# Moving one chunk pair of the cross-attention's memory values ahead of the mixer's output product

**Profiler page.** The page is one execution under the profiler, slowest core; times in us unless marked ns, Lnnn a source line. Parts: engine busy times, 40 slices in busy tenths (PEclk is TensorE's granted clock), DMA queues, the critical chain, the costliest instruction groups (busy, mean ns, idle before and its releaser), DMA issues. The chain is left out here.

```text
span 3680.8 us, 55968 instructions
## 1 busy us (share of the span) xinstructions
PE 3566.2 (97%) x22572; PEld 3258.7 (89%) x22572; DVE 2295.2 (62%) x3902; ACT 1473.8 (40%) x2191; POOL 960.2 (26%) x795
## 2 busy tenths in 40 slices
PE   8999999999999998999999999999999999999998
PEld 8988999998887688888668876899999999999998
DVE  7445465545754546555686444469988886677775
ACT  7254453223635435222475433333333443333333
POOL 4010022112401013111114000058956662111110
PEclk9999999999999999999999999999999999999999
DMA  4211233222221133222221222347869999999884
GB/s 153 70 46 59 75 115 98 92 92 86 70 70 58 52 109 120 93 97 92 80 79 49 75 93 75 96 150 260 258 197 262 294 285 338 314 308 309 306 308 137
DMA packets 293616, 544.69 MB, mean 148 GB/s; under 512 B 138288, under 2 KB 187568, under 8 KB 292976
## 3 DMA queue, kind: packets, MB, share of 16 engines
q1 hardware_dynamic: 185248, 394.34, 32.7%
q0 software_dynamic: 27648, 100.68, 8.2%
q10 hardware_dynamic: 80464, 46.10, 4.2%
HBM read 483.67 MB, written 56.62 MB: 147 GB/s over the span
## 5 line engine op out<-in xcount | busy, mean ns | idle before, releaser
L314 PE MATMUL PSM<-UX,PARTS 128*128 128x264 f32 (+3 forms) x2976 | 1017.0, 342 | 33.5 <-POOL PARTS L289 6.8
L272 ACT ACTIVATE PARTS<-RAW 128x1024 fp32r<-128x1024 f32 x612 | 645.3, 1056 | 953.0 <-PE PSM L316 486.8
L315 PE MATMUL PSM<-UX,PARTS 128*128 128x264 f32 (+3 forms) x2976 | 1001.3, 336 | 0.0
L316 PE MATMUL PSM<-UX,PARTS 128*128 128x264 f32 (+3 forms) x2976 | 1000.2, 336 | 0.0
L282 DVE TENSOR_TENSOR PARTS<-RAW,PARTS 128x1024 fp32r<-128x1024 f32 x549 | 694.2, 1270 | 487.8 <-ACT PARTS L272 487.6
L314 PEld LDWEIGHTS PSM<-UX,PARTS 128*128 128x128 f32 x2976 | 562.6, 189 | 91.0 <-issue 15.7
L315 PEld LDWEIGHTS PSM<-UX,PARTS 128*128 128x128 f32 x2976 | 562.5, 189 | 35.3 <-issue 1.9
L316 PEld LDWEIGHTS PSM<-UX,PARTS 128*128 128x128 f32 x2976 | 561.4, 189 | 35.0
L3102 PE MATMUL PSM<-AC,PARTS 128*128 128x416 f32 x1024 | 359.9, 351 | 2.2 <-DVE AC L3399 2.2
L3103 PE MATMUL PSM<-AC,PARTS 128*128 128x416 f32 x1024 | 359.1, 351 | 0.0
L3104 PE MATMUL PSM<-AC,PARTS 128*128 128x416 f32 x1024 | 359.1, 351 | 0.0
(11 more groups left out here) (510 smaller groups left out, 5858.6 us busy)
## 6 DMA issues: line engine op xcount, KB each, us to landing
RAW<-w_ff_dram SPq DMA_DIRECT2D x128, 512.0 KB, 3.2
RAW<-peer_u_dram SPq DMA_DIRECT2D x128, 512.0 KB, 4.4
RAW<-peer_v_dram SPq DMA_DIRECT2D x128, 512.0 KB, 5.1
RAW<-w_in_dram SPq DMA_DIRECT2D x116, 512.0 KB, 3.3
acts_dram<-MQ ACTq DMA_DIRECT2D x128, 208.0 KB, 4.4
MQ<-acts_dram SPq DMA_DIRECT2D x128, 208.0 KB, 3.9
MQ<-gates_dram SPq DMA_DIRECT2D x128, 208.0 KB, 4.8
RAW<-w_mix_o_dram SPq DMA_DIRECT2D x32, 512.0 KB, 3.5
```

What stands on the lines that cost most here:

```text
L272: e.activation(p[:, 0:1024], self.raw.of(i), ACT.Copy).then_inc(S.sem, S.tick("w", i))
L314: e.matmul(dst, wh[k], xh_[k][:, lo:hi], start=(k == 0), stop=False, skip_group_check=True)
L315: e.matmul(dst, wh[k], xl_[k][:, lo:hi], start=False, stop=False, skip_group_check=True)
L316: m = e.matmul(dst, wl[k], xh_[k][:, lo:hi], start=False, stop=(k == kk - 1), skip_group_check=True)
```

**Old kernel.**

- time, median of 3: 3680.57 us (3678.10 to 3683.18)
- the profiled execution's own time: 3682.65 us
- its span: 3680.8 us
- TensorE (PE) busy: 3566.2 us, 97%
- VectorE (DVE) busy: 2295.2 us, 62%
- ScalarE (ACT) busy: 1473.8 us, 40%
- GpSimd (POOL) busy: 960.2 us, 26%

**Reference program.**

```python
def hybrid_mixer(h, w_in, ..., w_out):
    ...
    o = gated_delta_rule(q, k, v, g, beta)
    o = rmsnorm(o, gdn_norm_w) * jax.nn.silu(z)
    y_gdn = o.reshape(bsz, s, GDN_VD)
    ...
    return jnp.concatenate([y_gdn, y_lru], axis=-1) @ w_out

def memory_cross_attention(h, mem_n, wq, wkv, wo):
    q = (h @ wq).reshape(bsz, s, XA_HEADS, XA_DH)
    kv = (mem_n @ wkv).reshape(bsz, m, 2, XA_HEADS, XA_DH)
    k, v = kv[:, :, 0], kv[:, :, 1]
    scores = jnp.einsum('bshd,bmhd->bhsm', q, k) * (XA_DH ** -0.5)
    p = jax.nn.softmax(scores, axis=-1)
    o = jnp.einsum('bhsm,bmhd->bshd', p, v).reshape(bsz, s, XA_HEADS * XA_DH)
    return o @ wo

# second_block
x = x + hybrid_mixer(rmsnorm(x, norm_mix_w), ...)
x = x + memory_cross_attention(rmsnorm(x, norm_xattn_w), rmsnorm(mem, norm_mem_w), ...)
```

**Patch.** The first pair of value chunks is computed after the last memory-key fills and ahead of the output product. The second pair takes the place where the first stood, ahead of the norm's sums; behind the sums two pairs are left where there were three. The weight stream is reordered to match: two value chunks, the four `og` chunks, then the other six value chunks. The places where ScalarE and VectorE prepare chunks are renumbered, and the copy of a value tile no longer prepares chunks itself.

```diff
         stream("xk", [A["xattn_wk_2"][c] for c in range(8)])
+        stream("xv", [A["xattn_wv_2"][c] for c in range(2)])
         stream("og", [A["w_out_g"][c] for c in range(4)])
-        stream("xv", [A["xattn_wv_2"][c] for c in range(8)])
+        stream("xv2", [A["xattn_wv_2"][c] for c in range(2, 8)])
         stream("xq", [A["xattn_wq_2"][c] for c in range(8)])
...
+        def xv_at(c):
+            return first["xv2"] + 2 * c - 2 if c else first["xv"]
+
+        def values_pe(e, c):
+            i = xv_at(c)
+            (wh, wl), (wh2, wl2) = W.both(i, 256), W.both(i + 1, 256)
+            for j in range(2):
+                xs = [[m[:, 128 * j:128 * j + 128] for m in mm] for mm in (memh, meml)]
+                tile_pe(e, ("xv", c, j), i + 1, xs, (wh + wh2, wl + wl2), 256, last=(j == 1))
+            W.parts.give(T, i)
+
+        def value_dve(e, c, j):
+            e.wait_ge(T.sem, T.at("xv", c, j))
+            e.tensor_copy(Vv[:, j, 256 * c:256 * c + 256], PSM[:, ps.of("xv", c, j), 0:256]).then_inc(
+                V.sem, V.tick("xv", c, j))
+            ps.give(V, "xv", c, j)
+
         def mxo_pe(e):
             fills_pe(e, LAST[0])
             onorm_pe(e, 1)
             fills_pe(e, *LAST[1:])
+            values_pe(e, 0)
             for o in range(8):
...
             yh_act(e, 1)
+            W.act(e, iG + 2)
             for o in range(8):
                 W.act(e, iG + o // 2 + 3)
...
             yl_dve(e, 1)
+            W.dve(e, iG + 2)
+            for j in range(2):
+                value_dve(e, 0, j)
             for o in range(8):
                 W.dve(e, iG + o // 2 + 3)
...
         def xa_pe(e):
-            def values(c):
...
-            values(0)
+            values_pe(e, 1)
             norm_pe(e, "xq", T2, sqX)
-            for c in range(1, 4):
-                values(c)
+            for c in range(2, 4):
+                values_pe(e, c)
...
-            W.act(e, first["xv"] + 5)
+            W.act(e, first["xv2"] + 3)
             rstd_act(e, "xq", T2, rsX_, 1.0 / D, "ss", 7)
-            halves_act(e, "xq", utX, T2, lambda k: W.act(e, first["xv"] + {2: 6, 4: 7}.get(k, 0)))
-            W.act(e, first["xv"] + 9)
+            halves_act(e, "xq", utX, T2, lambda k: W.act(e, first["xv2"] + {2: 4, 4: 5}.get(k, 0)))
+            W.act(e, first["xv2"] + 7)
...
         def xa_dve(e):
-            def value(c, j):
-                W.dve(e, first["xv"] + 2 * c + 3)
...
             def between(k):
                 if k == 4:
-                    value(1, 0)
-                    W.dve(e, first["xv"] + 6)
+                    value_dve(e, 2, 0)
+                    W.dve(e, first["xv2"] + 4)
                 if k == 6:
-                    value(1, 1)
-                    W.dve(e, first["xv"] + 7)
-
-            value(0, 0)
-            value(0, 1)
-            W.dve(e, first["xv"] + 5)
+                    value_dve(e, 2, 1)
+                    W.dve(e, first["xv2"] + 5)
+
+            W.dve(e, first["xv2"] + 3)
+            for j in range(2):
+                value_dve(e, 1, j)
             halves_dve(e, "xq", xT, lambda k: v2(8 + k), rsX_, utX, T2, between)
-            for c in range(2, 4):
-                for j in range(2):
-                    value(c, j)
+            for j in range(2):
+                value_dve(e, 3, j)
             for o in range(8):
                 W.dve(e, first["xq"] + o + 3)
```

More of the change, by code:

```diff
@@ L2701, in xa_pe @@
         def xa_pe(e):
-            def values(c):
-                i = first["xv"] + 2 * c
-                (wh, wl), (wh2, wl2) = W.both(i, 256), W.both(i + 1, 256)
-                for j in range(2):
-                    xs = [[m[:, 128 * j:128 * j + 128] for m in mm] for mm in (memh, meml)]
-                    tile_pe(e, ("xv", c, j), i + 1, xs, (wh + wh2, wl + wl2), 256, last=(j == 1))
-                W.parts.give(T, i)
-            values(0)
+            values_pe(e, 1)
             norm_pe(e, "xq", T2, sqX)
-            for c in range(1, 4):
-                values(c)
+            for c in range(2, 4):
+                values_pe(e, c)
             for o in range(8):
```

**Outcome.** Run time stayed within half a per cent, up by 0.16%.

The changed kernel takes 3689.32 us, median of 22 executions, beside 3682.28 us for the kernel before (22 executions as well). The ratio is 1.0016, 95% interval 1.0011 to 1.0022: slower by 4 to 8 us, about 6 by the ratio; the medians differ by 7.0 us. The median lies inside the forecast range of 3683.5 to 3691.0 us.

The account below looks back on a forecast made before the run. TensorE was taken to bound this stretch, a chain of its products where only waits can be won or lost. Terms 4.1 + 1.9 + 2.2 = 8.2 us, less a little for clock doubt, gave 3688.0 us, range 3683.5 to 3691.0.

Parts of the forecast that it names:

- VectorE's chain has no slack and is not shortened: Behind the norm's sums: the last pair's weight half, made inside VectorE's chain, stays ready 12.5 us after the sums ended.
- The gap shrinks by 1.6 us only: Ahead of the output product: of TensorE's 4.95 us gap only 1.6 us go; 3.4 us stay idle, enough for the clock's fall.
- The sums end 4.1 us later: Output product, next pair and norm's sums: one pair costs 5.75 us, the gap returns 1.6 us, so they end 4.1 us later.
- The work behind the sums is free to take away, and nothing is gained: Behind the norm's sums: with one pair instead of two, the 1.01 us wait grows to about 6.7; query product stays 4.1 late.
- The late subtraction, 1.9 us: Ahead of the query product: its first chunk's subtraction follows the last value copy; TensorE waits 0.4 + 1.2 us and hand-overs, about 1.9.
- The clock falls again, 2.2 us: In the longer wait behind the norm's sums: TensorE's clock probably falls again, costing 2.2 us.
- slower by over 0.2%: Whole kernel's time: chance 0.53 for slower, beside 0.43 for within 0.2% and 0.04 for faster.

**Why the prediction was right.**

**Main cause.** TensorE may start the last pair of value chunks only 12.5 us after the cross-attention norm's sums, because VectorE makes that pair's weight half in the middle of its own norm steps. The stretch from the last memory-key product to the query product took 60.4 us before and 67.5 us after. In all eight kernels that were profiled, from 19.52 to 19.54 us passed between the start of the sums and the start of that pair, whether two pairs, one pair or one pair and a part of another stood in between. Before, two pairs covered that time up to a wait of 1.01 us. The change left one pair there, and the wait became 6.76 us: the 5.75 us of work taken from this place saved nothing. The same 5.75 us were added ahead of the output product, where a gap of 4.95 us could take in only 1.5 us of them, since the pair itself had to wait 3.48 us for its second weight half. With the changed kernel as it was and only one pair put back behind the sums, the time went from 3689.32 to 3682.16 us, beside 3681.98 us for the kernel before (ratio 1.0001, 0.9991 to 1.0010): this removes the loss.

**What the prediction took for given.** It said that VectorE's chain has no slack and is not shortened. From the sums' end on that is so. But in the changed kernel both chunks of the last pair had been asked for by 2115.35, their buffers came free when the pair ahead of the sums ended, before 2123.93, and until 2130.79 and 2133.46 ScalarE and VectorE had nothing to do, with 9.01 and 9.11 us of idle time just before. Only the order of their two programs puts the half behind the sums. No run made it earlier, so what that gives back is open; an estimate from the changed kernel's rows is up to 6.8 us of wait and 1.5 us of half clock.

**The gap shrinks by 1.6 us only.** The prediction read from the trace that the pair's second weight half would come with the first of two subtractions behind the output norm's scaling, 1.6 us before the output product could have started. The wait went from 4.95 to 3.48 us, 1.47 us less. It also said that the clock would still fall in what is left of the gap, as it had fallen sooner than that before. It did, but only just: at about 2088.6, 3.6 us after TensorE's last matmul where it had been 2.5 us before, and 0.2 us after the pair had begun. With that half made ahead of the norm's scaling, the wait and the fall of the clock there were both gone, the stretch fell from 67.5 to 62.8 us, and the time to 3681.69 us beside 3682.49 us for the kernel before (ratio 1.0003, 0.9995 to 1.0012). The lateness of one weight half was thus worth 4.7 us of the stretch: this second repair, too, brings the time back to where it cannot be told from the kernel before, though the stretch stays 2.4 us longer.

**The sums end 4.1 us later.** Measured 3.77 us (from the last key product to the start of the sums 38.79 us, 35.02 before). The size was slightly off because the half-clock time was not the same in both: before, the output product lost about 2.1 us to it (30.07 us with the pair behind it, 27.99 at full clock); after, the pair lost 1.6 us (7.32 for 5.75).

**The work behind the sums is free to take away, and nothing is gained.** This held exactly: 12.5 us before, 12.5 us after. In the kernel before, cutting 5.0 us of matmuls at this place lengthened the wait from 1.01 to 6.04 us and saved no time at all: the kernel took 3688.59 us beside 3681.98 us.

**The late subtraction, 1.9 us.** The change puts the subtraction for the first query chunk behind the last value copy. The wait for it measured 1.70 us, and all of it cost 1.85 us: with one pair put back behind the sums, from the last pair to the query product it took 7.68 us where it took 5.83 in the kernel before, both at full clock. With the two query chunks subtracted ahead of the last value copies the wait was gone.

**The clock falls again, 2.2 us.** It fell, as forecast, and cost 1.5 us in the profiled execution: from the last pair to the query product it took 9.16 us, for 7.68 at full clock with the same late subtraction. In four other kernels with a wait of 6 to 7 us in this place the fall cost from 1.9 to 2.7 us, so it differs from execution to execution. The Trainium skill, TensorE: Matmul & The Clock Gate, in "HAM oscillation — how this bites in real kernels", describes the same course: a wait long enough lets the clock drop, and the next batch of matmuls starts slow. This case's trace agrees, with 0.50 granted at 2140 and a return to 1.00 after 2146. That the clock is a cause by itself was not separated: with 36 more matmuls in this wait only 2.44 us of it were left, and the clock fell all the same.

**The sum.** Forecast 8.2 us by terms and 3688.0 us as a time; the stretch grew by 7.1 us (67.48 - 60.39), the medians by 7.0 us, the ratio is 1.0016. Every term was a little too large: 3.8 us measured for 4.1, 1.85 for 1.9, and above all the clock's, 1.5 for 2.2. The largest chance was put on slower by over 0.2%, which is 7.4 us or more; the ratio lies at 0.16%, with an interval that reaches 0.22%, so on that line the measurement does not decide.

**What stays open.** The profiled execution after is only 3.6 us longer than the one before, since it was 2.7 us ahead when the changed part began, and a further 1.6 us came back later, where the clock fell at about 2233.6 us in the execution before and not in the one after; 0.8 us of that was lost again by the end. These are differences between executions, not of the change. With the cut behind the sums the kernel before became 6.6 us slower, of which the stretch shows 2.9 us. In its one profile, a wait of 5.44 us in the retrieval feed-forward, with a fall of the clock, stands where the kernel before has waits of 1.48 and 0.77 us; whether the cut values or chance made it is open. The two repairs, the half made early and the pair put back behind the sums, were not run together.

**What to carry to other kernels.**

Before work is moved into a gap, ask what it covers where it stands: if another engine's steps end there whatever this one does, the work was free, and it costs its full length wherever it cannot fill a gap. Ask as well whether data or buffers put that step so late, or only the order of the program, as here: then that order is the first thing to change. Then ask when the moved work's own inputs are ready; here the weight half was made by the very engine that causes the gap, and the filler started 3.48 us into 4.95. The Trainium skill, Perfetto Trace Analysis, "Optimization Strategies", advises to work on the engines that block the critical path when TensorE waits; this case agrees, as making one weight chunk earlier on ScalarE and VectorE won 4.7 us of the stretch where moving TensorE's own work lost 7.1 us.

**What the runs showed of the hardware.**

The clock's falls were less regular than one profile suggests. It fell with each wait of 3.5 to 5 us ahead of the output product, in the changed kernel only 0.2 us after the wait was over, and also towards the end of a wait of only 2.44 us, while waits of 1.01 and 1.70 us left it at 1.00. The same pair of value tiles took 5.8 us at full clock and 7.07, 7.17, 7.32 and 8.46 us behind the same 3.5 us wait in four kernels (one profiled execution each). A change of a few microseconds in a program with many such waits is therefore better read from one stretch of the trace, between two common points, than from the difference of two spans.
